# The seven-product scheme carried over to the branch products of the merge, with the gating of a pair done behind VectorE's other moves

## The diff under test

The pair's two branch steps are now made together, by seven quarter products of two matmuls each (14 in place of 16), as the gates' are by seven of four. VectorE makes the four sums of the branch's quarters once for each branch and half of the output (the difference of two quarters is written over one of them, so the second half doesn't make it again), and for each pair four operations on the weights and four additions of parts; ScalarE copies four parts out of PSUM. The result lies in SBUF, and both steps are gated from there. On VectorE the order is now: additions of the branch parts, modulation moves, rotations, move of the attention values, and then the gating of the pair; in PE's order the two modulation groups follow the pair's products. ScalarE's next overwriting of the gate buffers waits on the gating (`gated`).

```diff
@@ gate_block, branch_block, branches_beside
-    return len(SEVENS) + m // 2
+    return len(SEVENS) + 2 * (m // 2)
+def branch_block(m):
+    return gate_block(m) + 1
-        return (u - 1, u) if u % 2 else ()
-    return {11: (10,), 12: (11,), 14: (12,), 15: (13,), 17: (14,), 18: (15,)}.get(u, ())
+        return u - 1 if u % 2 else None
+    return {12: 10, 15: 12, 18: 14}.get(u)
@@ buffers
+        def branch_quarters(n):
+            return [br3[:, 4 * n + 2 * i:4 * n + 2 * i + 2, HALF * j:HALF * (j + 1)] for i in range(2) for j in range(2)]
+        branch_turn1 = small[:, 0:TOK].rearrange("p (k t) -> p k t", k=2)
+        branch_turn2 = xr[:, 1536:1536 + TOK].rearrange("p (k t) -> p k t", k=2)
+        branch_ht4 = [small[:, TOK:TOK + HALF], xr[:, 1536 + TOK:1536 + TOK + HALF]]
+        def branch_parts(m):
+            second = xr[:, 2560:2560 + TOK] if m == 0 else ar[:, 9984:9984 + TOK] if m < 12 else br[:, 2560:2560 + TOK]
+            return [lr, second]
@@ TensorE
+                def half_product(out, w, h, first, last_one):
+                    for k in range(2):
+                        last = mm(out, w[:, k, :], h[k] if h is branch_ht4 else h[:, k, :], first and k == 0, last_one and k == 1)
+                    return last
+                    b = branch_block(m)
                     w = view(on.wait_block(pe, ("wb", half, n, q // 2))[:, 0:4 * 256], 4)
-                    feature_major(("proj", half, n, q), w, br3, slice(P * (q % 2), P * (q % 2) + P), 4 * n)
-                    if modulated(l, m):
-                        modulation(*mod_beside(m))
-                    if m == TURNED_BESIDE and l < DEPTH - 1:
-                        vector_turned(0)
+                    a11, a12, a21, a22 = branch_quarters(n)
+                    x = on.wait_slot(pe, ("proj", half, n, q))
+                    left, right = x[:, 0:HALF], x[:, 512:512 + HALF]
+                    half_product(left, w[:, 0:2, 0:P], a11, True, True).then_inc(on.product, 1)
+                    half_product(right, w[:, 2:4, 0:P], a21, True, True).then_inc(on.product, 1)
+                    y = on.wait_slot(pe, ("proj", half, n, q + 1))
+                    low, high = y[:, 0:HALF], y[:, 512:512 + HALF]
+                    pe.wait_ge(on.summed, weights_summed(b, 0))
+                    half_product(low, ws1, branch_turn1, True, True).then_inc(on.product, 1)
+                    pe.wait_ge(on.summed, weights_summed(b, 1))
+                    pe.wait_ge(on.kept, 3 * b + 1)
+                    half_product(left, w[:, 0:2, 0:P], branch_turn2, False, True).then_inc(on.product, 1)
+                    half_product(high, w[:, 2:4, P:2 * P], branch_ht4, True, True)
+                    pe.wait_ge(on.kept, 3 * b + 3)
+                    half_product(left, w[:, 0:2, P:2 * P], a12, False, True).then_inc(on.filled, 1)
+                    half_product(low, w[:, 2:4, 0:P], a22, False, True).then_inc(on.filled, 1)
+                    for i in (m, m + 1):
+                        if modulated(l, i):
+                            modulation(*mod_beside(i))
+                        if i == TURNED_BESIDE and l < DEPTH - 1:
+                            vector_turned(0)
@@ ScalarE, gate_parts
-                        on.wait_moved(act, ("proj",) + merge_step(m - 1))
+                        act.wait_ge(on.gated, m)
+                def branch_kept(m):
+                    half, n, q = merge_step(m)
+                    b = branch_block(m)
+                    x, y = on.slot(("proj", half, n, q)), on.slot(("proj", half, n, q + 1))
+                    first, second = branch_parts(m)
+                    if m:
+                        act.wait_ge(on.gated, m)
+                    else:
+                        act.wait_ge(on.bra_ready, 2)
+                    act.wait_ge(on.product, 4 * b + 1)
+                    f(first[:, 0:HALF], x[:, 0:HALF], ACT.Copy).then_inc(on.kept, 1)
+                    act.wait_ge(on.product, 4 * b + 3)
+                    f(second[:, HALF:TOK], y[:, 0:HALF], ACT.Copy).then_inc(on.kept, 1)
+                    act.wait_ge(on.product, 4 * b + 4)
+                    f(first[:, HALF:TOK], x[:, 0:HALF], ACT.Copy).then_inc(on.kept, 1)
+                    on.wait_filled(act, ("proj", half, n, q))
+                    f(second[:, 0:HALF], x[:, 0:HALF], ACT.Copy).then_inc(on.part_ready, 1)
@@ VectorE (quarters_summed_first, _second and _last take n, the number of 128-row parts of half a block: 4 as before, 2 here)
+                def branch_turned(n, first):
+                    a11, a12, a21, a22 = branch_quarters(n)
+                    if first:
+                        step(tt(a12, a22, a12, ALU.subtract))
+                    step(tt(branch_turn2, a12, a11, ALU.add))
+                    tt(branch_turn1, a22, branch_turn2, ALU.subtract)
+                    for k in range(2):
+                        tt(branch_ht4[k], a21[:, k, :], branch_turn2[:, k, :], ALU.subtract)
+                def branch_summed_first(m):
+                    w = branch_weights(m, True)
+                    if m % 4 == 0 and m < MERGE_STEPS - 4:
+                        n = merge_step(m)[1]
+                        if m == 0:
+                            dve.wait_ge(on.brb_ready, 4)
+                        if m == 4:
+                            dve.wait_ge(on.bra_ready, GLA_H)
+                        if n == 2:
+                            on.wait_moved(dve, ("pv", UNITS // 2 - 1))
+                        branch_turned(n, m not in (8, 12))
+                    quarters_summed_first(branch_block(m), w, 2)
+                def branch_summed_second(m):
+                    quarters_summed_second(branch_block(m), branch_weights(m), 2)
+                    quarters_summed_last(branch_block(m), branch_weights(m), 2)
+                def branch_added(m):
+                    half, n, q = merge_step(m)
+                    b = branch_block(m)
+                    x, y = on.slot(("proj", half, n, q)), on.slot(("proj", half, n, q + 1))
+                    first, second = branch_parts(m)
+                    dve.wait_ge(on.kept, 3 * b + 1)
+                    tt(first[:, 0:HALF], x[:, 512:512 + HALF], first[:, 0:HALF], ALU.add)
+                    on.wait_filled(dve, ("proj", half, n, q))
+                    dve.wait_ge(on.part_ready, 3 * len(SEVENS) + m // 2 + 1)
+                    moved(tt(second[:, HALF:TOK], x[:, 0:HALF], second[:, HALF:TOK], ALU.add))
+                    tt(second[:, 0:HALF], y[:, 512:512 + HALF], second[:, 0:HALF], ALU.add)
+                    on.wait_filled(dve, ("proj", half, n, q + 1))
+                    moved(tt(first[:, HALF:TOK], y[:, 0:HALF], first[:, HALF:TOK], ALU.add))
+                    on.wait_moved(dve, ("proj", half, n, q + 1))
                 def gated(m):
                     half, n, q = merge_step(m)
-                    key = ("proj", half, n, q)
-                    out = tok2(mg3[:, 4 * half + q, :])
-                    ps = on.wait_filled(dve, key)
+                    out = mg3[:, 4 * half + q, :]
+                    part = branch_parts(m - m % 2)[m % 2]
                     dve.wait_ge(on.gate_ready, 5 * (m // 2) + 4 + m % 2)
                     if n == 1:
-                        moved(tt(out, ps2(ps), tok2(sig[m % 2]), ALU.mult))
+                        tt(out, part, sig[m % 2], ALU.mult).then_inc(on.gated, 1)
+                        return
+                    step(tt(part, part, sig[m % 2], ALU.mult))
+                    last = tt(out, out, part, ALU.add)
+                    if n == 2:
+                        last.then_inc(on.merged, 1)
+                        dve.wait_ge(on.merged, 4 * half + q + 1)
+                        dve.sem_inc(on.gated, 1)
                     else:
-                        moved(tt(tok2(gtmp), ps2(ps), tok2(sig[m % 2]), ALU.mult))
-                        on.wait_moved(dve, key)
-                        last = tt(out, out, tok2(gtmp), ALU.add)
-                        if n == 2:
-                            last.then_inc(on.merged, 1)
-                            dve.wait_ge(on.merged, 4 * half + q + 1)
-                        else:
-                            step(last)
-                    if modulated(l, m):
-                        modulation(*mod_beside(m))
-                    if m == TURNED_BESIDE and l < DEPTH - 1:
-                        vector_turned(0)
+                        last.then_inc(on.gated, 1)
+                def modulated_beside(m):
+                    for i in (m, m + 1):
+                        if modulated(l, i):
+                            modulation(*mod_beside(i))
+                        if i == TURNED_BESIDE and l < DEPTH - 1:
+                            vector_turned(0)
+                def pair_gated(m):
+                    for i in (m, m + 1):
+                        gated(i)
+                    dve.wait_ge(on.gated, m + 2)
@@ VectorE, inside the loop over attention units
+                    branch = branches_beside(u)
```

(84 more changed lines are left out.)

## The program it belongs to

```python
h = x * (1 + sc_a) + sh_a
aq, ak, av, ag, alr_f, alr_b, bz, cq, ck, cv, mg = split_cols(h @ lp["w_in"], IN_WIDTHS)
...                                    # br_a: linear attention, br_b: chunk gMLP, br_c: window attention
branches = jnp.stack([br_a, br_b, br_c], axis=2)
proj = jnp.einsum('blnc,ncd->blnd', branches, lp["w_branch"])
gates = jax.nn.sigmoid(mg).reshape(B, L, N_BRANCH, D_MODEL)
y = jnp.sum(gates * proj, axis=2) @ lp["w_out"]
x = layer_norm(alpha * x + gt_a * y, lp["ln1_g"], lp["ln1_b"])
...                                    # then a mixture of experts and a second layer norm
```

## The kernel as it stood

| | |
|---|---|
| median of 3 runs | 2034.06 us (2028.87 to 2034.08) |
| the profiled execution: time, span | 2030.73 us, 2028.9 us |
| TensorE (PE) busy | 1932.5 us, 95% of the span |
| VectorE (DVE) busy | 964.2 us, 48% |
| ScalarE (ACT) busy | 476.7 us, 23% |
| mean granted TensorE clock | 0.988 of full speed |
| chain that ended last | PE 81%, DVE 7%, DMA 7%, ACT 2% |

### Profiler output for the unedited kernel

The page is one execution under the profiler, slowest core; times in us unless marked ns, Lnnn a source line. Parts: engine busy times, 40 slices in busy tenths (PEclk is TensorE's granted clock), DMA queues, the critical chain, the costliest instruction groups (busy, mean ns, idle before and its releaser), DMA issues.

```text
span 2028.9 us, 25598 instructions
## 1 busy us (share of the span) xinstructions
PE 1932.5 (95%) x10181; PEld 1280.3 (63%) x10181; DVE 964.2 (48%) x1826; ACT 476.7 (23%) x873; POOL 136.6 (7%) x195
## 2 busy tenths in 40 slices
PE   5999999999999998999889999999999999999996
PEld 3787776667766785333367777756677677743333
DVE  2355235544444577333373553354444446673335
ACT  1342124333331001000033422342334210100001
POOL 2000000000010003000030010000000100030001
PEclk8999999999999999999999999999999999999998
DMA  9692112433245517999672211133332522479994
GB/s 364 227 324 66 50 53 74 143 100 108 93 144 182 186 55 262 349 358 346 245 247 94 63 55 63 32 107 114 118 104 84 166 73 104 146 272 350 354 351 187
DMA packets 138567, 345.58 MB, mean 170 GB/s; under 512 B 10368, under 2 KB 82608, under 8 KB 128784
## 3 DMA queue, kind: packets, MB, share of 16 engines
q1 hardware_dynamic: 110992, 248.98, 35.5%
q0 software_dynamic: 20832, 72.23, 9.8%
q10 hardware_dynamic: 6624, 22.70, 2.7%
HBM read 286.40 MB, written 60.10 MB: 171 GB/s over the span
## 4 chain that ended last, share of the span: by engine, by line
PE 81%; DVE 7%; DMA 7%; ACT 2%; issue 1%; POOL 0%; SPq 0%; POOLq 0%; DVEq 0%; ACTq 0%
PE PS L1104 76%; DMA store<-in_expert_w_up_dram 4%; PE PS L1108 4%; DMA ar<-in_ada_w_dram 1%; DVE ar L1927 1%; DMA mg<-rows_h,whole 1%; ACT ar L1664 1%; DVE xr L1927 1%; DVE mg L1927 0%; ACT store L1664 0%; ACT xr L1664 0%; DVE ar L2151 0%; DVE st L1933 0%; DMA mg<-rows,whole 0%; DVE ar L2149 0%
## 5 line engine op out<-in xcount | busy, mean ns | idle before, releaser
L1104 PE MATMUL PS<-store 128*128 128x320 f32 (+2 forms) x3360 | 882.6, 422 | 12.3 <-ACT ar L1664 3.9
L1104 PEld LDWEIGHTS PS<-store 128*128 128x128 f32 (+1 forms) x3360 | 623.0, 188 | 246.8 <-issue 27.3
L1104 PE MATMUL PS<-store,mg 128*64 (+2 forms) x2152 | 499.9, 534 | 16.1 <-DMA store<-in_expert_w_up_dram 7.6
L1104 PEld LDWEIGHTS PS<-store,mg 128*64 128x64 f32 (+1 forms) x2152 | 232.2, 155 | 229.8 <-issue 205.7
L1664 ACT ACTIVATE xr<-PS 128x320 f32<-128x320 f32 (+1 forms) x156 | 63.8, 414 | 419.6 <-PE PS L1104 419.6
L1927 DVE TENSOR_TENSOR store<-store 128x512 f32<-128x512 f32 (+1 forms) x168 | 118.4, 727 | 80.1 <-PE PS L1104 76.3
L1927 DVE TENSOR_TENSOR xr<-PS,xr 128x320 f32<-128x320 f32 x96 | 44.8, 487 | 179.1 <-ACT xr L1664 161.8
L1664 ACT ACTIVATE mg<-PS 128x256 f32<-128x256 f32 x66 | 25.4, 384 | 400.8 <-PE PS L1104 259.8
L1664 ACT ACTIVATE ar<-PS 128x640 f32<-128x640 f32 (+5 forms) x114 | 57.9, 544 | 233.1 <-PE PS L1108 170.9
L1927 DVE TENSOR_TENSOR mg<-PS,mg 128x256 f32<-128x256 f32 x33 | 14.0, 424 | 189.9 <-ACT mg L1664 189.9
L1664 ACT ACT_TABLE_LOAD x78 | 100.1, 1283 | 1.4
(11 more groups left out here) (265 smaller groups left out, 1698.2 us busy)
## 6 DMA issues: line engine op xcount, KB each, us to landing
store<-in_w_in_dram SPq DMA_DIRECT2D x50, 1024.0 KB, 6.2
store<-in_ada_w_dram SPq DMA_DIRECT2D x43, 1024.0 KB, 5.2
store<-in_expert_w_gate_dram SPq DMA_DIRECT2D x33, 1024.0 KB, 8.4
store<-in_expert_w_up_dram SPq DMA_DIRECT2D x33, 1024.0 KB, 10.8
store<-in_expert_w_down_dram SPq DMA_DIRECT2D x33, 1024.0 KB, 5.6
rows<-const POOLq DMA_DIRECT2D x2, 8960.0 KB, 35.8
rows<-ar ACTq DMA_DIRECT2D x33, 512.0 KB, 9.0
mg<-rows SPq DMA_DIRECT2D x27, 512.0 KB, 12.5
```

Of the source, the lines that this page charges most:

```text
L1104: return nc.tensor.matmul(out, lhsT, rhs, start=start, stop=stop, skip_group_check=True)
```

## Forecast, written ahead of the run

The prediction took PE as the bound where the change acts: 26 us gained from removed matmuls, less 15 us of waits and other costs, gives a net gain of 11 us, to 2023 us, range 2014 to 2032.

## Timing with the edit

The kernel now needs 1.2% more time.

The changed kernel takes 2056.96 us (median of 4 executions, 2056.62 to 2058.69) against 2031.71 us for the kernel before (4 executions): ratio 1.0125, 95% interval 1.0111 to 1.0139. It is 25 us slower.

A forecast was written before the change was run, and what follows sets the result against it.

The forecast's parts named there:

- Fewer matmuls, 26 us gained: In each of 24 pairs over two layers, two of 16 branch matmuls go, 1.09 us a pair: 26 us gained.
- The rotations cost 2 more: In the pairs beside attention, the rotations were said to add 2 us to the total lost, with no working given.
- The end of the merge, 3.3 and 2.2 us more: PE waits longer for both gatings after the last modulation move: 3.3 us more in layer 0, 2.2 in layer 1.
- The first late pair, 2.1 us twice: PE waits for VectorE's attention-branch sums, made only after the values are moved: 2.1 us, twice.
- ScalarE's copies behind the exponentials, 3 us: In 16 pairs beside attention, ScalarE's first copy stands behind two exponentials, perhaps 0.2 us each: 3 us lost.
- The slack of 1.1 us in a late pair: In a late pair, VectorE's chain of 7.6 us fits beside PE's 8.7 us of work, by 1.1 us.
- The strongest way to slower: Late-pair slack gone in most pairs, each of 24 stopping PE 1 us beyond it: about 2047 us; chance of slower 0.08.

## Review

### Why the prediction was wrong

The kernel was forecast 11 us faster and came out 25 us slower. **The main cause is the place of the rotations on VectorE.** The change joins two branch steps that had the rotations between them, so that in units 1 and 3 of each layer (pieces of the window attention) three rotations (6.1 us on VectorE) now stand between the last modulation move and the move of the attention values. PE needs the values' PSUM slot and stops for 3.40 us, four times in all. At the stops its granted clock fell to the 1.2 GHz level, and eight records of a product that took 2.42 us took 3.77 us behind one. With the rotations moved ahead of the branch pair, and the first of them ahead of the scaling of the probabilities, and all else of the change kept, the kernel took 2036.2 us, 20.8 us less. In the kernel before, the rotations put behind both branch steps and nothing else changed made it 27.6 us slower (2058.96 us), with the same 3.40 us waits.

Point by point:

- *Fewer matmuls, 26 us gained.* This held. A late pair went from 26.1 to 24.7 us, 1.4 us less where 1.09 was said. With the two largest stops removed (rotations moved, and the last pair of each layer made by plain products and gated in the old way, with one overwritten quarter of the branch not put back) the kernel took 2025.97 us, 0.4% below the kernel before. In the two merges of that run PE took 9.0 us less although it waited 15.4 us more: 24.4 us for 22 pairs, 1.1 us a pair.
- *"The rotations cost 2 more".* This is the step that failed. The prediction gave no reason for the 2 us; they have the size of a few hops and not of the chain of operations. Three rotations are nine operations of 0.69 us; before, they ran under the second branch step's 4.5 us of products, and after the change PE had only swaps, values and two short transposes beside them. The sum should have put 6.1 us of VectorE against some 3 us of PE, four times. The two runs named above, with the rotations moved away and with them moved in alone, measured 21 to 28 us, the clock's part included.
- *What a stop costs.* The sum had only the waits. The trace has 41.0 us more at the lower clock in the two merges and the output products behind them, 35.1 of them behind the ends of the stops, and at half the rate these are worth at most 17.5 us. The clock has a cost of its own: with idle transposes in the stops, and the stops as long as ever, the kernel took 5.4 us less, and the output product's first part went from 35.0 back to 32.4 us. The Trainium skill ("TensorE: Matmul & The Clock Gate", the list of terms) puts the penalty at the throttled time times the share of pulses held back. By that the 41.0 us more are an estimate of 20.5 us. The trace agrees at the output products, where 5.4 and 5.6 us at the lower clock lie behind the stops and the products took 2.7 and 2.8 us longer; for the whole sum no run shows it.
- *The end of the merge, 3.3 and 2.2 us more.* The waits were right: 3.97 us for 0.83 and 4.39 us for 1.83, so 3.1 and 2.6 more. The clock behind them, 2.7 and 2.8 us, was missing. With the last pair made by plain products the kernel took 5.9 us less.
- *The first late pair, 2.1 us twice.* Measured 1.8 us.
- *ScalarE's copies behind the exponentials, 3 us.* PE's waits for ScalarE grew by 1.0 us a layer, so 2.
- *Nothing for the units left empty.* Pairing the steps also leaves units 11, 14 and 17 with neither gate nor branch products, 5 us long, and there PE waits 1.5 us each time for the scaled probabilities: 4.6 us a layer, 9.2 in all, none of it before. The trace shows this; no run took it away. It had no place in the sum.
- *The slack of 1.1 us in a late pair.* This held: behind the first late pair no wait stands in a late pair's rows. The strongest way to slower was looked for in the chain that was worked out, where nothing was wrong, and not in the one that was given 2 us without a sum.

In sum, PE's waits grew by 18.6 and 18.0 us in the two merges. With the gain of 26 us, the 26.5 us that the merges and output products grew by leaves some 16 us for the clock, and 35.1 us at half rate can hold that (17.5 us). So 26.5 of the 28.0 us between the two profiled executions (the medians lie 25 us apart) are accounted for in size; only the split between waits and clock rests on this subtraction.

Forecast and outcome lie 36 us apart. The rotations make up 19 to 26 us of that, the units left empty 9 us and the clock at the end of the merges 5 us, some 34 to 40 us together. The first of these is shown by runs, the clock at the end of the merges by the run with idle transposes, and the empty units only by the trace.

### What to carry to other kernels

When a change joins two pieces of work, look first at what stood between them: it had been hiding under the second piece, and has to be priced against what the bounding engine still has to do beside it, as a sum of its operations and not as a hop. On a kernel bound by TensorE, write a stop of 3 to 4 us down with what the clock takes behind it: here up to 6.4 us at half rate behind a stop of 3.40 us, an estimate of 3.2 us on top. The cheapest test of such a cause is to make the same change of order in the old kernel, alone.

### What the runs showed of the hardware

The granted clock fell at every stop of 3.4 to 4.4 us, between 2.4 us ahead of its end and 0.9 us behind it, and the lower level lasted 3.4 or 6.8 us each time. Shorter stops were not alike. Behind a stop of 2.0 us (in the changed kernel with the rotations put first in their unit) it fell for 3.4 us in four of four places. Behind one of 1.8 us at the first late pair, which had gaps of 1.0 and 0.4 us shortly ahead of it, it didn't fall in either layer of the changed kernel. Behind the same 1.5 us wait for the probabilities in unit 11 of the changed kernel it fell for 3.4 us in layer 1 and not in layer 0. So the length of the stop alone doesn't decide it. With 13 transposes of a constant, 1.64 us of work in a stop of 4 us, the granted clock stayed full at the end of the merge of layer 0, and with 14 in layer 1; with 11 of them, 1.36 us, in units 1 and 3 the lower stretch was 3.4 us in each of the four places, where it had been 6.8 us in three of them.
